# Feed-forward of a two-layer decoder step: sums over tokens moved ahead of the norm's root, other buffers for the first down operands, low parts spread over two slots, the old residual loaded row by row

## The chip, the cores and the metric

The kernel runs on one core of one Trainium2 chip. The metric is device time in microseconds for one execution; lower is better. The engines work side by side, each through its own instructions in order: TensorE (PE, with weight loads as PEld), VectorE (DVE), ScalarE (ACT), GpSimd (POOL), and SyncE (SP), which issues the transfers between HBM and on-chip memory. They meet only at semaphores.

## The reference, cut to what matters

The program computes a two-layer decoder over 1024 prompt tokens and 64 sample tokens, 1088 columns in all, with 1024 features. Each layer has an attention part (its outputs, caches and state are written too), and then the part that the change is in:

```python
hf = rmsnorm(x, prm['g_pre_ffn'][i])
f = jnp.square(jax.nn.relu(hf @ prm['w_ff1'][i])) @ prm['w_ff2'][i]
x = x + rmsnorm(f, prm['g_post_ffn'][i])
gate = jax.nn.sigmoid(rmsnorm(x, prm['g_ple'][i]) @ prm['w_ple_gate'][i])
x = x + (p[i] @ prm['w_ple'][i]) * gate
```

`w_ff1` is 1024 x 4096 and `w_ff2` 4096 x 1024, all in float32.

## The kernel before, in words

**Precision.** Every float32 operand is split into a rounded high part (fp32r) and the low part that is left, and a product is three matmul passes: high x high, low x high, high x low. ScalarE makes high parts of activations, VectorE the low ones; GpSimd makes both for weights.

**Slots.** The feed-forward weights come in 32 slots of 1 MB: up slots 0 to 15 (256 columns of `w_ff1` each), down slots 16 to 31 (512 x 512 of `w_ff2` each). Up slots 0 and 1 are plain. The 30 others go through seven block products in place of eight (M1, M2, M6, M5, M7, M3, M4, in this order, `PRODUCTS`), each of 24 matmuls of 272 columns (`product`, line 1385). Two down slots make one block (`down_block`): the first of the two (s = 0) and the second (s = 1) use the same seven right operands. There are eight blocks in a layer.

**Weights.** SyncE refills two raw buffers in turn (`feed_ff(u, par)`, `load_slot`, line 414). The refill of slot u waits on `w_made` until GpSimd has split slot u - 2. GpSimd (`split_products`) forms sums of a slot's quarters and splits them into one ring, `w_ring`; each area of it is overwritten only when the product that reads it is done in the slot before (`room(nth)`), so the last split, M4's, waits for the seventh product of the slot ahead.

**Hidden activations.** For each up slot VectorE and ScalarE take the products out of PSUM, apply the relu with the norm's root `rs2`, square, and form four mixtures (`mixtures`, lines 2604 to 2607). SyncE stores the seven operands of the slot to HBM (`store_hid`). In the down part it loads them again, 544 KB for each operand and block (`load_hid(b, j)`, line 686), into two buffers HID_RAW in `tmp`, by j % 2. ScalarE rounds operand j (`op_highs`, line 1916), VectorE subtracts (`op_lows`, line 2666, counted in `op_made`), and the load of operand j waits until j - 1 operands of the block are made. All seven operands of block b + 1 are made while the second slot of block b runs: low j follows accumulation j (`accumulate`, lines 2719 to 2723, counted in `acc_made`).

**Order on TensorE.** PSUM holds two products. Product j of a slot waits for the accumulation of product j - 2, also over the edge between slots: the second product of a slot waits for the seventh accumulation of the slot before. In a block's first slot each product waits for its operand as well.

**The start.** Before the fast up slots, VectorE forms sums and differences of the activations' halves (`raw_t`, line 2618) and their low parts (`lows_of_t`, line 2625), and takes the four quarters of the second plain slot (`taken`, line 2631). ScalarE scales four half-rows of XA ahead of it (line 1895), after x_keep has been stored (`x_out`).

**The old residual.** After the down part x_keep is added to the result. It is loaded as one transfer (line 727) into `xd_late`. Copies of cache parts that are outputs (`copy_batch(n, part)`, from HBM to HBM) are put into SyncE's order between the loads.

Of the kernel before, what the change touches and what calls it, by code (L numbers as in the profile page):

```python
# [15 lines left out]
F32 = mybir.dt.float32  # L16
# [109 lines left out]
def build(nc, a):  # L126
# [17 lines left out]
    with ExitStack() as ctx:  # L144
# [118 lines left out]
        hid_out, hid_in = (sem("hid_out0"), sem("hid_out1")), (sem("hid_in0"), sem("hid_in1"))  # L263
# [12 lines left out]


# [21 lines left out]
        HID_RAW = [TMP[:, b, 0:PADS] for b in range(2)]  # L299
# [99 lines left out]
        def _(sp):  # L399
# [220 lines left out]
            for layer in range(2):  # L620
# [62 lines left out]
                def load_hid(b, j):  # L683

                    src = hid[bass.ds(b * 2, 2), :, HID_AT[PRODUCTS[j]], :].rearrange("s p n -> p s n")
                    sp.dma_start(HID_RAW[j % 2].rearrange("p (s n) -> p s n", s=2), src).then_inc(hid_in[j % 2], 16)

# [11 lines left out]
                store_hid(14, 0)  # L699
                feed_ff(17, 1)  # L700
# [43 lines left out]
                xin.add(16)  # L744
# [751 lines left out]
        def _(act):  # L1496
# [272 lines left out]
            for layer in range(2):  # L1769
# [100 lines left out]
                log_of_sums(1)  # L1870
                log_of_sums(2)
# [21 lines left out]
                act.wait_ge(x_out, X_OUT[layer])  # L1893
                for k in range(4):
# [1051 lines left out]
```

## Time and profile before

| | before |
|---|---|
| median of 3 runs | 3467.28 us (3464.98 to 3468.36) |
| profiled execution | 3472.45 us |
| its span, first to last instruction | 3470.7 us |
| TensorE busy (matmul) | 3137.5 us, 90% |
| VectorE, GpSimd, ScalarE busy | 52%, 46%, 30% |
| mean granted TensorE clock | 0.951 of 2.4 GHz |

The span is one execution on the chip, taken by the profiler; the runs are taken without it. A matmul's end is modelled, so the busy share says that TensorE sets the pace, not that it is at its peak. Idle time in brackets is the time in which the engine did nothing before the entry, with the instruction that ended it. SPq is SyncE's queue of transfers.

### The profile page before, as it was taken

How to read it: one execution, taken by the hardware profiler on the slowest of the kernel's cores; microseconds unless marked ns; L12 is line 12 of the kernel's file. 1: busy time of each engine (PE TensorE's matmuls, PEld its weight loads, DVE VectorE, ACT ScalarE, POOL GpSimd, SP SyncE). 2: the span in 40 equal slices, each digit the busy share in tenths (PEclk: the TensorE clock that was granted, in tenths of full speed). 3: DMA queues.
4: the chain of work that ended last, by engine and by line, in shares of the span. 5: the costliest groups of instructions: out<-in, count | busy, mean ns of one | idle time of the engine just before them, and what ended most of it. 6: DMA issues, size and time to landing. Idle time of an engine off the chain costs nothing.

```text
span 3470.7 us, 57005 instructions
## 1 busy us (share of the span) xinstructions
PE 3137.5 (90%) x22561; PEld 2992.8 (86%) x22561; DVE 1810.9 (52%) x2207; ACT 1056.0 (30%) x2112; POOL 1590.9 (46%) x946
## 2 busy tenths in 40 slices
PE   5999999995799899989998999897988998799988
PEld 4998998983598799989998899787978997799978
DVE  7625013034644755566766551573375555576654
ACT  3107035062143422221113430692252222111151
POOL 2220220210011599978996222100237998799821
PEclk8999999987799999999999999997999999899999
DMA  2321320348621245557554021002124555644311
GB/s 102 111 85 45 119 88 23 125 149 317 276 93 54 102 171 200 193 177 255 179 182 148 25 101 37 30 0 85 37 99 166 200 197 191 219 138 143 118 37 64
DMA packets 137369, 440.97 MB, mean 127 GB/s; under 512 B 21049, under 2 KB 40697, under 8 KB 114041
## 3 DMA queue, kind: packets, MB, share of 16 engines
q1 hardware_dynamic: 137224, 438.97, 35.6%
q8 instruction: 100, 1.64, 0.2%
q14 instruction: 45, 0.36, 0.0%
HBM read 327.37 MB, written 169.98 MB: 143 GB/s over the span
## 4 chain that ended last, share of the span: by engine, by line
PE 66%; DVE 15%; DMA 7%; ACT 6%; issue 4%; SPq 1%; ACTq 0%; DVEq 0%
PE psum L1385 25%; PE psum L977 21%; PE psum L1002 7%; DMA tmp<-hid 4%; PE psum L915 3%; PE psum L1049 3%; DVE tq L2666 3%; PE psum L1074 2%; PE psum L949 2%; DVE xa L2723 1%; DMA v_sb<-in_v_seen 1%; PE psum L1060 1%; DVE xa L2618 1%; DVE rs L2042 1%; ACT pr L1588 1%
## 5 line engine op out<-in xcount | busy, mean ns | idle before, releaser
L791 POOL CAST w_hi<-w_raw 128x2048 fp32r<-128x2048 f32 x49 | 99.6, 2033 | 1596.1 <-PE psum L977 965.6
L1385 PE MATMUL psum<-tq,w_ring 128*128 128x272 f32 x5088 | 664.4, 291 | 64.5 <-DVE xa L2723 34.5
L1385 PEld LDWEIGHTS psum<-tq,w_ring 128*128 128x128 f32 x5088 | 653.0, 190 | 70.0 <-DVE xa L2723 38.0
L1385 PE MATMUL psum<-h_lo,w_ring 128*128 128x272 f32 x3200 | 491.3, 291 | 16.3 <-DVE xa L2723 12.5
L799 POOL TENSOR_TENSOR w_ring<-w_raw,w_ring 128x1024 fp32r<-128x1024 f32 x240 | 467.5, 1948 | 19.2
L1385 PEld LDWEIGHTS psum<-h_lo,w_ring 128*128 128x128 f32 x3200 | 438.5, 191 | 22.7 <-DVE xa L2723 17.6
L2723 DVE TENSOR_TENSOR xa<-xa,psum 128x1088 f32<-128x1088 f32 x208 | 266.5, 1281 | 170.7 <-PE psum L1385 169.7
L2167 DVE TENSOR_TENSOR sm<-psum,mask 128x512 f32<-128x512 f32 (+1 forms) x160 | 94.4, 590 | 462.8 <-PE psum L1049 458.5
L1385 PE MATMUL psum<-h_hi,w_ring 128*128 128x272 f32 x1792 | 303.5, 292 | 30.2 <-ACT xa L1933 16.1
L977 PE MATMUL psum<-h_hi,w_hi 128*128 128x364 f32 x1392 | 309.3, 331 | 5.5 <-DVE h_lo L2032 5.5
L798 POOL CAST w_ring<-w_raw 128x1024 fp32r<-128x1024 f32 x240 | 262.5, 1094 | 109.3 <-PE psum L1385 78.8
L1385 PEld LDWEIGHTS psum<-h_hi,w_ring 128*128 128x128 f32 x1792 | 257.9, 192 | 31.6 <-ACT xa L1933 16.6
L977 PE MATMUL psum<-h_lo,w_hi 128*128 128x364 f32 x1104 | 245.4, 331 | 5.5 <-DVE h_hi L2072 5.5
L977 PEld LDWEIGHTS psum<-h_hi,w_hi 128*128 128x128 f32 x1392 | 244.3, 190 | 5.9 <-DVE h_lo L2032 5.7
L792 POOL TENSOR_TENSOR w_lo<-w_raw,w_hi 128x2048 fp32r<-128x2048 f32 x49 | 235.8, 4812 | 3.9
L1916 ACT ACTIVATE tq<-tmp 128x1088 fp32r<-128x1088 f32 x64 | 71.4, 1115 | 467.8 <-PE psum L1385 277.0
L1002 PE MATMUL psum<-w_hi,h_hi 128*128 128x256 f32 x648 | 185.5, 286 | 20.9 <-DVE h_lo L2032 19.2
L977 PEld LDWEIGHTS psum<-h_lo,w_hi 128*128 128x128 f32 x1104 | 192.5, 189 | 6.2 <-DVE h_hi L2072 5.8
L977 PE MATMUL psum<-h_hi,w_lo 128*128 128x364 f32 x864 | 191.7, 330 | 0.0
L1002 PE MATMUL psum<-w_hi,h_lo 128*128 128x256 f32 x648 | 184.2, 284 | 0.0
L2666 DVE TENSOR_TENSOR tq<-tmp,tq 128x1088 fp32r<-128x1088 f32 x64 | 129.7, 2028 | 71.9 <-ACT tq L1916 71.8
L1002 PE MATMUL psum<-w_lo,h_hi 128*128 128x256 f32 x576 | 163.7, 284 | 0.0
(365 smaller groups left out, 5902.2 us busy)
## 6 DMA issues: line engine op xcount, KB each, us to landing
w_raw<-in_wall SPq DMA_DIRECT2D x109, 1024.0 KB, 5.0
tmp<-hid SPq DMA_DIRECT2D x112, 544.0 KB, 3.8
kt_sb<-in_kt_seen SPq DMA_DIRECT2D x8, 2304.0 KB, 11.7
hid<-tmp SPq DMA_DIRECT2D x16, 1088.0 KB, 4.2
hid<-rs SPq DMA_DIRECT2D x32, 544.0 KB, 5.1
hid<-xa SPq DMA_DIRECT2D x16, 1088.0 KB, 4.2
va<-in_v_seen SPq DMA_DIRECT2D x8, 1152.0 KB, 12.8
v_sb<-in_v_seen SPq DMA_DIRECT2D x8, 1152.0 KB, 13.9
```

Source lines behind the costliest of these rows:

```text
L791: step(pool.tensor_copy(high[:, 0:n], raw[:, 0:n]))
L792: pool.tensor_tensor(low[:, 0:n], raw[:, 0:n], high[:, 0:n].bitcast(F32), ALU.subtract).then_inc(split, 1)
L798: step(pool.tensor_copy(hi, src))
L799: return pool.tensor_tensor(lo, src, hi.bitcast(F32), ALU.subtract)
L915: mm = pe.matmul(UNIT[m][:, c, :], w[:, kc, m * P:m * P + P], x[:, kc, c * CH:(c + 1) * CH], start=kc == 0 and w is WH and x is XH, stop=k ...
L977: mm = pe.matmul(UNIT[s][:, c, :], w[:, kc, cols], x[:, kc, c * CH:(c + 1) * CH], start=first, stop=last)
L1002: mm = pe.matmul(psum[:, 3 * s + c, 0:256], x[:, kc], w[:, kc, :], start=kc == 0 and x is XH and w is WH, stop=kc == KC - 1 and x is XL)
L1049: mm = pe.matmul(psum[:, k % 2, hh * 256:hh * 256 + nk * P], staged[:, h, :], K[:, kt], start=True, stop=True)
L1385: mm = pe.matmul(psum[:, bank + 2 * m + c, 0:QUARTER], w[:, kc, m * P:m * P + P], x[:, kc, c * QUARTER:(c + 1) * QUARTER], start=fresh and ...
L2167: dve.tensor_tensor(out, psum[:, k % 2, :].rearrange("p (h c) -> p h c", h=2)[:, :, 0:nk * P], m.unsqueeze(1).broadcast_to([P, 2, nk * P]) ...
L2666: dve.tensor_tensor(DOWN_FLAT[j][1], HID_RAW[j % 2], DOWN_FLAT[j][0].bitcast(F32), ALU.subtract).then_inc(op_made, 1)
L2723: ins = dve.tensor_tensor(out, out, src, ALU.subtract if name in ("M5", "M3") else ALU.add)
```

## The change

Six edits, in both layers:

- At the start ScalarE scales its four half-rows ahead of the second and third `log_of_sums` and the root; VectorE does eight `raw_t` ahead of the two relus that need the root, and the first `mixtures` after the first four low parts. The last plain quarter is taken one batch later.
- HID_RAW has five buffers: two in `tmp`, one in `rs2`, two in XA rows 4 to 7. `raw_at` says which operand goes where, with another order for block 0.
- Block 0's operands 0 and 1 are loaded after slot 16's refill and the store of slot 13, its operands 2 and 3 after the store of slot 14. Its last mixtures move into the first accumulations.
- Low parts of M3 and M4 are made in the first slot of the next block (`here`), the five others in the second slot, those of M5 and M7 one accumulation later (`next_slot`).
- For every further block, SyncE issues operands 0, 1 and 6 ahead and 2 to 5 in `rest_of_block`, with the refills and copies put between them.
- The old residual is loaded in eight transfers, one row of XDL each (`load_old`), and two groups of copies stand at other places.

```diff
-        HID_RAW = [TMP[:, b, 0:PADS] for b in range(2)]
+        HID_RAW = [TMP[:, b, 0:PADS].rearrange("p (s n) -> p s n", s=2) for b in range(2)] \
+            + [rs2[:, 0:PADS].rearrange("p (s n) -> p s n", s=2), XA[:, 4:6, first], XA[:, 6:8, first]]
+        def raw_at(j, first_block):
+            return (3, 4, 0, 1, 3, 4, 0)[j] if first_block else (0, 1, 0, 1, 0, 1, 2)[j]
...
                 feed_ff(16, 0)
-                store_hid(14, 0)
-                feed_ff(17, 1)
+                sp.wait_ge(tq_made, 16 * layer + 16)
                 sp.wait_ge(hid_out[0], houts[0].at)
                 sp.wait_ge(hid_out[1], houts[1].at)
                 load_hid(0, 0)
                 load_hid(0, 1)
-                for j in range(2, 6):
-                    sp.wait_ge(op_made, ops.at + j - 1)
+                copy_batch(6, 0)
+                store_hid(14, 0)
+                feed_ff(17, 1)
+                sp.wait_ge(hid_out[0], houts[0].at)
+                load_hid(0, 2)
+                load_hid(0, 3)
+                for j in range(4, 7):
+                    sp.wait_ge(op_made, ops.at + j - 3)
                     load_hid(0, j)
+                store_hid(15, 1)
                 feed_ff(18, 0)
-                store_hid(15, 1)
-                sp.wait_ge(op_made, ops.at + 5)
-                load_hid(0, 6)
+                sp.wait_ge(prod, prods.add(N_UP))
+                sp.wait_ge(x_out, xout.at)
+                def load_old(m):
+                    sp.dma_start(XDL[:, bass.ds(m, 1), :], x_keep[:, bass.ds(m, 1), :]).then_inc(x_in, 16)
+                load_old(6)
+                load_old(7)
+                feed_ff(19, 1)
                 sp.wait_ge(hid_out[1], houts[1].at)
-                def block_loads(b, u):
-                    sp.wait_ge(op_made, ops.add(7))
-                    load_hid(b, 0)
-                    load_hid(b, 1)
-                    feed_ff(u, 1)
-                    for j in range(2, 7):
+                sp.wait_ge(op_made, ops.add(7))
+                for j in (0, 1, 6):
+                    load_hid(1, j)
+                def rest_of_block(b, between=lambda: None):
+                    for j in range(2, 6):
                         sp.wait_ge(op_made, ops.at + j - 1)
                         load_hid(b, j)
-                block_loads(1, 19)
-                sp.wait_ge(prod, prods.add(N_UP))
-                sp.wait_ge(x_out, xout.at)
-                sp.dma_start(XDL, x_keep).then_inc(x_in, 16)
-                copy_batch(6, 0)
+                        if j == 3:
+                            between()
+                with turns(sp, 6, {wmd: 10, ops: 7, stored: n_copies[1]}) as i:
+                    rest_of_block(i + 1, lambda: feed_ff(i * 2 + 20, 0))
+                    load_old(i)
+                    copy_batch(i, 1)
+                    sp.wait_ge(op_made, ops.at + 5)
+                    load_hid(i + 2, 0)
+                    feed_ff(i * 2 + 21, 1)
+                    sp.wait_ge(op_made, ops.at + 6)
+                    load_hid(i + 2, 1)
+                    sp.wait_ge(op_made, ops.add(7))
+                    load_hid(i + 2, 6)
+                rest_of_block(7)
+                ops.add(7)
                 copy_batch(7, 0)
-                with turns(sp, 6, {wmd: 10, ops: 7, stored: n_copies[1]}) as i:
-                    feed_ff(i * 2 + 20, 0)
-                    block_loads(i + 2, i * 2 + 21)
-                    copy_batch(i, 1)
-                ops.add(7)
                 copy_batch(6, 1)
                 copy_batch(7, 1)
...
                 log_of_sums(1)
+                act.wait_ge(sq_made, squ.at)
+                act.wait_ge(x_out, X_OUT[layer])
+                for k in range(4):
+                    act.activation(XA[:, k, second], XA[:, k, second], ACT.Copy, scale=G[:, layer, 2, k:k + 1]).then_inc(b12_made, 1)
                 log_of_sums(2)
                 inverse_root(rs2)
...
+                    squared(Y[1][1], relu_made, rel.add())
+                    squared(Y[0][1], relu_made, rel.add())
                     if last_slot:
                         op_highs((2, 3))
-                    squared(Y[1][1], relu_made, rel.add())
-                    squared(Y[0][1], relu_made, rel.add())
                     squared(Y[1][0], up_added, upa.add(4))
...
-                for m in range(2):
-                    u.wait(dve, m == 1)
-                    dve.scalar_tensor_tensor(chunked(TMP[:, m, :]), UNIT[m], 0.0, chunked(rs2), ALU.max, ALU.mult).then_inc(free[m], 1)
-                    u.free[m].add()
-                mixtures(0, squares=2)
...
                     raw_t(XA[:, k, second], XA[:, 4 + k, second], 4 + k, 0, XA[:, k, second], ALU.subtract)
+                for m in range(2):
+                    u.wait(dve, m == 1)
+                    dve.scalar_tensor_tensor(chunked(TMP[:, m, :]), UNIT[m], 0.0, chunked(rs2), ALU.max, ALU.mult).then_inc(free[m], 1)
+                    u.free[m].add()
                 for k in range(4):
                     dve.wait_ge(tq_raw, raws.at - 3)
                     raw_t(XA[:, 4 + k, second], XA[:, 4 + k, second], 4 + k, 0, XA[:, k, first], ALU.add)
                 lows_of_t(TQ2L, XA[:, 4:8, second], TQ2H)
+                mixtures(0, squares=2)
...
                 taken(2)
                 lows_of_t(TQ3L, XA[:, 0:4, second], TQ3H)
+                taken(3)
                 lows_of_t(TQ4L, XA[:, 4:8, first], TQ4H)
...
-                    if last_slot:
-                        op_lows((2, 3))
...
-                    stored(1 - par)
-                    mixtures(par)
+                    if last_slot:
+                        op_lows((2, 3))
+                    else:
+                        stored(1 - par)
+                        mixtures(par)
...
-                op_lows((4,))
-                accumulate(0, True, {0: lambda: op_lows((5,)), 1: lambda: op_lows((6,))})
-                every = {j: (lambda j=j: op_lows((j,))) for j in range(7)}
-                accumulate(1, True, every)
+                def lows_behind(at, first_block=False):
+                    return {n: (lambda j=j: op_lows((j,), first_block)) for n, j in at.items()}
+                def last_mixtures():
+                    stored(0)
+                    mixtures(1)
+                    hout[1].add(48)
+                accumulate(0, True, {**lows_behind({0: 4, 1: 5, 3: 6}, True), 2: last_mixtures})
                 dve.wait_ge(hid_out[1], hout[1].at)
+                here, next_slot = {1: 5, 3: 6}, {0: 0, 1: 1, 2: 2, 4: 3, 5: 4}
+                accumulate(1, True, lows_behind(next_slot))
                 step(dve.memset(rs[:, :], 0.0))
                 with turns(dve, 6, {prd: 14, acc: 14, oph: 7}):
-                    accumulate(0, False)
-                    accumulate(1, False, every)
-                accumulate(0, False)
+                    accumulate(0, False, lows_behind(here))
+                    accumulate(1, False, lows_behind(next_slot))
+                accumulate(0, False, lows_behind(here))
```

## Rows read from the trace of the kernel before

**Rows 1.** Timeline of TensorE, entries with idle time ahead, both layers' feed-forward.

```profile
1191.22 1.28 PE L1385 MATMUL psum<-h_hi,w_ring 128*128 128x272 f32 x4 [5.94 <-DVE xa L2631]
...
1212.23 4.58 PE L1385 MATMUL psum<-tq,w_ring 128*128 128x272 f32 x24 [5.98 <-ACT tmp L1929]
...
1497.93 1.28 PE L1385 MATMUL psum<-h_hi,w_ring 128*128 128x272 f32 x4 [7.61 <-ACT xa L1933]
...
1876.26 4.79 PE L1385 MATMUL psum<-h_lo,w_ring 128*128 128x272 f32 x24 [2.56 <-DVE xa L2723]
...
2597.93 1.27 PE L1385 MATMUL psum<-h_hi,w_ring 128*128 128x272 f32 x4 [6.10 <-DVE xa L2631]
...
3022.26 5.67 PE L1385 MATMUL psum<-tq,w_ring 128*128 128x272 f32 x24 [17.43 <-DVE xa L2723]
...
3303.48 4.79 PE L1385 MATMUL psum<-h_lo,w_ring 128*128 128x272 f32 x24 [2.48 <-DVE xa L2723]
```

**Rows 2.** Chain of waits, in order of time: start us, us, what.

```profile
1658.39 21.36 PE psum L1385 x168
```

**Rows 3.** Timeline of TensorE in one down block of layer 0.

```profile
1613.66 9.32 PE L1385 MATMUL psum<-tq,w_ring 128*128 128x272 f32 x72 [1.21 <-DVE xa L2723]
...
1631.82 12.22 PE L1385 MATMUL psum<-tq,w_ring 128*128 128x272 f32 x96
...
1654.00 3.18 PE L1385 MATMUL psum<-tq,w_ring 128*128 128x272 f32 x24
...
1658.39 9.32 PE L1385 MATMUL psum<-tq,w_ring 128*128 128x272 f32 x72 [1.21 <-DVE xa L2723]
```

**Rows 4.** Timeline of VectorE in the second slot of that block.

```profile
1639.47 3.41 DVE L2666 TENSOR_TENSOR tq<-tmp,tq 128x1088 fp32r<-128x1088 f32 x1
...
1644.00 1.28 DVE L2666 TENSOR_TENSOR tq<-tmp,tq 128x1088 fp32r<-128x1088 f32 x1
...
1654.75 2.40 DVE L2666 TENSOR_TENSOR h_lo<-tmp,h_lo 128x1088 fp32r<-128x1088 f32 x1 [0.94 <-ACT h_lo L1916]
```

**Rows 5.** SyncE's waits, 1460 to 1900 us: total us, times, longest.

```profile
SPq L414 <- POOL w_ring L799: 166.4, 15, 21.1
```

**Rows 6.** Timeline of SyncE's queue in that block.

```profile
1634.67 0.35 SPq L414 DMA_DIRECT2D w_raw<-in_wall  x1
...
1638.52 14.62 SPq L686 DMA_DIRECT2D tmp<-hid  x5
...
1659.16 0.35 SPq L414 DMA_DIRECT2D w_raw<-in_wall  x1
...
1660.30 0.97 SPq L686 DMA_DIRECT2D tmp<-hid  x2
```

**Rows 7.** Timeline of VectorE at the start of layer 0's feed-forward.

```profile
1163.32 2.50 DVE L2612 SCALAR_TENSOR_TENSOR tmp<-psum,sq 128x1092 f32<-128x1092 f32 x2 [12.32 <-ACT sq L1515]
...
1172.13 9.46 DVE L2618 SCALAR_TENSOR_TENSOR xa<-xa,param 128x544 f32<-128x544 f32 x12
...
1184.06 5.72 DVE L2618 SCALAR_TENSOR_TENSOR xa<-xa,param 128x544 f32<-128x544 f32 x4
```

**Rows 8.** Transfers: count, KB each, us from issue to landing (last: issued 1660.30).

```profile
x_keep<-xa SPq DMA_DIRECT2D x1, 1456.0 KB, 6.8
...
tmp<-hid SPq DMA_DIRECT2D x112, 544.0 KB, 3.8
...
tmp<-hid SPq DMA_DIRECT2D x1, 544.0 KB, 7.2
```

**Rows 9.** Timeline of ScalarE at the start of layer 0's feed-forward.

```profile
1166.87 2.65 ACT L1895 ACTIVATE xa<-xa,param 128x544 f32<-128x544 f32 x4
```

**Rows 10.** The page's groups: busy us, mean ns of one, idle before.

```profile
L2723 DVE TENSOR_TENSOR xa<-xa,psum 128x1088 f32<-128x1088 f32 x208 | 266.5, 1281 | 170.7 <-PE psum L1385 169.7
...
L1916 ACT ACTIVATE tq<-tmp 128x1088 fp32r<-128x1088 f32 x64 | 71.4, 1115 | 467.8 <-PE psum L1385 277.0
```

**Rows 11.** Stretch of 4.80 us: PE, PEld, DVE, ACT, POOL busy, then PEclk.

```profile
3022.20:3027.00 4.80, 4.74 (x21) 4.74 (x22) 4.80 (x4) 1.11 (x1) 4.64 (x3) 0.50 0.45 123
```

More of the change, by code:

```diff
@@ L262, in build @@
             sem("up_copied"), sem("up_added"), sem("relu_made"), sem("hid_made"), sem("hid_mixed"))
-        hid_out, hid_in = (sem("hid_out0"), sem("hid_out1")), (sem("hid_in0"), sem("hid_in1"))
+        hid_out, hid_in = (sem("hid_out0"), sem("hid_out1")), tuple(sem(f"hid_in{k}") for k in range(5))
         op_high, op_made, acc_made = sem("op_high"), sem("op_made"), sem("acc_made")
@@ L275, in build, with halved @@
         TQ3 = tiles(tq3, KC)
+        def halved(ap):
+            return ap.rearrange("p (s n) -> p s n", s=2)
         def quarters(ap):
@@ L685, in load_hid @@
                     src = hid[bass.ds(b * 2, 2), :, HID_AT[PRODUCTS[j]], :].rearrange("s p n -> p s n")
-                    sp.dma_start(HID_RAW[j % 2].rearrange("p (s n) -> p s n", s=2), src).then_inc(hid_in[j % 2], 16)
+                    at = raw_at(j, isinstance(b, int) and b == 0)
+                    sp.dma_start(HID_RAW[at], src).then_inc(hid_in[at], 16)
                 feed_ff(2, 0)
@@ L743, in _ @@
                 fed[0] = W_GATE[layer]
-                xin.add(16)
+                xin.add(128)
                 xm.add(24)
@@ L1891, in squared @@
                     act.activation(q, q, ACT.Square).then_inc(hid_made, 1)
-                act.wait_ge(x_out, X_OUT[layer])
-                for k in range(4):
-                    act.activation(XA[:, k, second], XA[:, k, second], ACT.Copy, scale=G[:, layer, 2, k:k + 1]).then_inc(b12_made, 1)
                 raw_t, made_t = 16 * layer, 16 * layer
@@ L1910, in highs_of_t4, with op_highs @@
                     highs_of_t(TQ4H, XA[:, 4:8, first], tq_raw, raw_t + 12)
-                def op_highs(js):
+                def op_highs(js, first_block=True):
                     for j in js:
-                        act.wait_ge(hid_in[j % 2], hin[j % 2].add(16))
-                        act.activation(DOWN_FLAT[j][0], HID_RAW[j % 2], ACT.Copy).then_inc(op_high, 1)
+                        at = raw_at(j, first_block)
+                        act.wait_ge(hid_in[at], hin[at].add(16))
+                        act.activation(halved(DOWN_FLAT[j][0]), HID_RAW[at], ACT.Copy).then_inc(op_high, 1)
                 def up_fast(par, first_slot=False, last_slot=False):
@@ L1956, in next_highs @@
                         act.wait_ge(prod, prd.at + 7 + j + 1)
-                        op_highs((j,))
+                        op_highs((j,), False)
                     prd.add(14)
-                with turns(act, 7, {prd: 14, hin[0]: 64, hin[1]: 48}):
+                with turns(act, 7, {prd: 14, hin[0]: 48, hin[1]: 48, hin[2]: 16}):
                     next_highs()
@@ L2076, in residual @@
             def residual(layer, kind, X, high_, low_, tail):
-                dve.wait_ge(x_in, xin.add(16))
+                dve.wait_ge(x_in, xin.add(16 if X is XD else 128))
                 def cut(i):
@@ L2627, in taken @@
                 def taken(n):
-                    for i, j, bank in ((1, 1, 6), (0, 0, 0), (0, 1, 2), (1, 0, 4))[n:n + 2]:
+                    for i, j, bank in ((1, 1, 6), (0, 0, 0), (0, 1, 2), (1, 0, 4))[n:n + (1 if n > 1 else 2)]:
                         dve.wait_ge(*((full, u.full.add()) if n == 0 or (i, j) == (0, 1) else (slot_done, u.done.add())))
@@ L2660, in _, with op_lows @@
                 mixtures(1)
-                def op_lows(js):
+                def op_lows(js, first_block=True):
                     for j in js:
                         dve.wait_ge(op_high, oph.add())
-                        dve.tensor_tensor(DOWN_FLAT[j][1], HID_RAW[j % 2], DOWN_FLAT[j][0].bitcast(F32), ALU.subtract).then_inc(op_made, 1)
+                        dve.tensor_tensor(halved(DOWN_FLAT[j][1]), HID_RAW[raw_at(j, first_block)], halved(DOWN_FLAT[j][0]).bitcast(F32),
+                                          ALU.subtract).then_inc(op_made, 1)
                 def up_fast(par, last_slot=False):
@@ L2701, in _ @@
                 up_fast(1, last_slot=True)
-                hout[1].add(48)
                 def quad(hs, i, j):
```

2 lines of the change are left out of this document (removed).

## Prediction

> **What bounds the kernel now.** I read the page first: by the table above TensorE is busy for 90% of the span, so time is gained or lost only where TensorE waits or slows. The change touches only the feed-forward, which runs twice. The timeline of TensorE, cut to entries with idle time ahead of them, shows its waits there [rows 1]. The chain of waits then gives the unit of work: seven products in a row, 168 matmuls, take 21.36 us when nothing holds them [rows 2]. That is one weight slot, 3.05 us a product. Line 1385 runs 30 such slots in each layer (14 up, 16 down), 640.8 us.
>
> In layer 0 TensorE is done with the two plain up slots 5.94 us before 1191.22, at 1185.28, and with line 1385 at 1876.26 + 4.79 = 1881.05 [rows 1]: 695.8 us, so 55.0 are lost. In layer 1 it is 2591.83 to 3308.27 [rows 1]: 716.4 us, 75.6 lost. The sum to beat is 130.6 us. The reader should see in rows 1 where it lies: at the start (waits of 5.94 and 5.98), at the last up slot (7.61), in layer 1 at the third down block (17.43), and at the end (2.56). The down blocks lose a little each: the first matmul after the wait comes at 1613.66 and again at 1658.39 [rows 3], a period of 44.73 against 42.72.
>
> I call a down block's two slots A and B; S is the moment TensorE begins slot B, T the moment it ends it. In the block of rows 3, S is 1631.82 and T is 1654.00. During slot B the seven right operands of the next block are made one after another: a load of 544 KB, ScalarE's rounding (line 1916), VectorE's subtraction (line 2666, the "low"), with an accumulation (line 2723) for each product between the lows. The second product of slot A must wait for the accumulation of slot B's seventh product; that one stood behind a low that began at 1654.75, had waited 0.94 for ScalarE, and took 2.40 [rows 4]; TensorE went on at 1658.39 [rows 3].
>
> The last view is SyncE's queue with what it waits for. A weight buffer is refilled (line 414) only when GpSimd has split the slot two before; these waits are 166.4 us in the stretch of layer 0 [rows 5]. By the code GpSimd's last split of a slot needs the seventh product of the slot ahead of it, so a refill cannot leave before that slot ends. Rows 6 show it: refills at 1634.67, 2.85 after S, and at 1659.16, 5.16 after T. On this the forecast rests.
>
> **What the change takes away.** (a) Start. Now VectorE idles 12.32 us until the root, then does relus, mixtures and twelve sums in turn [rows 7], and TensorE's fifth product begins at 1212.23 instead of 1185.28 + 4 x 3.05 = 1197.5. That is 14.7 late, and the first 24 matmuls take 4.58 instead of 3.18 [rows 1, 3]: 16.1 us. After: ScalarE's four scalings wait for the last third of x_keep. It is issued before VectorE falls idle at 1163.32 - 12.32 = 1151.0 and lands in 6.8 [rows 7, 8], by 1157.8. The scalings take 0.66 each [rows 9], so eight sums of 0.79 (9.46 for twelve) run from 1158.5 to 1164.8, 6.3 us that lie in the idle time. The relus (2.50) end at 1167.3, four more sums at 1170.5, four lows, half as wide as those of 1.28 in rows 4, at 1173.1. The first mixtures take 2.6 (four such instructions) to 6.3 (all that lies between relus and sums now), the last four sums 3.2 to 5.72 [rows 7], two plain quarters 1.4: 1179.7 to 1186.4, with TensorE due at 1185.28. So the wait of 5.94 is nearly gone. Twelve lows, two quarters, the second mixtures, then sum, relu, square and copy remain in front of the fifth product: 7.8 to 11, 1.4, 2.6 to 6.3, 2.7 to 3.0. It comes between its due time and 1208; I take 1203.1, 5.6 late, with 1.4 for the slow start 7 us (bounds 1 and 12).
>
> (b) Last up slot. The copy that frees the sixth product stands behind two roundings on ScalarE, for which the 7.61 waits [rows 1]; their data now land only after the store of slot 14. In XA rows 4 to 7 they are there early, and two roundings of 1.12 [rows 10] fit in the 3.05 of a product. The 7.61 goes; 0.5 stays (0 to 2).
>
> (c) First down block. Slot A holds five lows and the last mixtures between its accumulations. At 1.28 an accumulation [rows 10], 1.28 to 3.41 a low [rows 4] and 2.6 to 6.3 the mixtures, accumulations four and five come 0 to 3.5 late each: 3 us (0 to 7). Slot B is worse: its operands 0, 1 and 6 are loaded behind the refill of slot 19, which leaves 2.85 after S. Load S + 4.0, landed about S + 9.5, rounded S + 10.65, low S + 12 to 14; accumulation two ends at S + 13.3 to 15.4, where product four is due at 9.15. With product five and the slow matmuls this costs 9.5 (5 to 13). Sum 12.5 (5 to 20).
>
> (d) Old residual by rows, copies moved. Now ten copies of layer 1 stand ahead of a refill and two loads, and the 17.43 follows [rows 1]. One group of five goes ahead of the last up slots, one behind the last block, and rows of 546 KB replace one load of 4368 KB. The wait goes. The moved copies cost nothing where they are: at the first place SyncE would next wait for mixtures, at the second for weights. Without that cover it is a few us, once a layer.
>
> (e) Lows over two slots. Slot B holds five lows instead of seven; those of M3 and M4 come after accumulations two and four of the next slot A, due at its sixth and seventh product. Alone this would take the 2.0 us off each block.
>
> **What it adds.** (f) In the loop, rest_of_block issues loads 2 and 3, then feed_ff(20 + 2i), then loads 4 and 5. That refill needs slot B's seventh product, so load 4 cannot leave before T + 2.85. Now loads 2 to 6 all leave within slot B, from 1638.52 to 1653.1 [rows 6]. Behind the refill are queued loads 4 and 5; behind load 4, ScalarE's rounding 4 and VectorE's low 4, which the new order puts behind accumulation six and **ahead of accumulation seven**; and for accumulation seven waits the second product of the next slot A.
>
> Step by step: refill T + 2.85; load 4 1.14 later, as from 1659.16 to 1660.30 [rows 6], T + 3.99. A load lands in 3.8 as a rule and in 7.2 right behind a refill and a copy [rows 8]; here it is behind a refill alone, so I take 5.5: T + 9.5. Rounding 1.15 with its signal, T + 10.65. Low 1.3, with GpSimd done: T + 11.95. Accumulation 1.3: T + 13.25. The product is due at T + 3.05: a wait of 10.2. After such a wait the granted clock is at its lower level, 0.50 or 1.2 GHz [rows 11]: 24 matmuls took 4.58 after 5.98 us and 5.67 after 17.43, against 3.18 [rows 1, 3]; 1.8 on top. So 12.0 us a boundary (9.9 with a landing of 3.8 and 1.4 for the clock; 17.4 with the refill at T + 5.16 as now, 7.2, a longer low and 2.5). There are six in each layer (i = 0 to 5), 72 us; ahead of the last block no refill stands between the loads.
>
> (g) Load 1 of the block after stands behind the odd refill, 2.85 after S: issued S + 4.0, landed S + 9.5, rounded S + 10.65, low 2.0 (1.28 to 3.41), accumulation three ends at S + 14. The fifth product is due at S + 12.2: 1.8 late, with a part of the clock 3 (0.5 to 6). Six in each layer, 18.
>
> (h) The end keeps its 2.56 and 4.79 - 3.18 = 1.6 [rows 1, 3]: 4.2.
>
> The Trainium skill, page "SBUF — State Buffer", section "SBUF: two separate sides", says that a VectorE instruction with two SBUF inputs and a GpSimd one that reads SBUF lock each other out for a whole instruction. The trace agrees in that one low takes 1.28 and another 3.41 [rows 4]. By the rule low 4 would stay short beside an idle GpSimd; held as the one at 1639.47 was, it would be 2.1 longer, 25 us over twelve boundaries.
>
> **The sum.** Lost after, in each layer: 7 + 0.5 + 12.5 + 72 + 18 + 4.2 = 114.2; twice that, 228.4, against 130.6: **98 us slower**. The profiled execution took 3472.45, 1.75 above its span and 5.2 above the median of the runs shown; the difference goes on the median: 3467.28 + 98 = 3565 us. What decides is the pair (f) and (g), 15 us a block. With x for the pair, 24.2 + 6x = 65.3 gives x = 6.9: there the change would break even.
>
> **Rivals.** R1, faster: the refill does not hold load 4, because GpSimd's last split comes before slot B's end, or low 4 is not where I read it. All else in the change speaks for it, as it takes waits away; against it speak the refills of rows 6 and the order in the code. Then (f) goes, (g) is 2 in all and (c) 5: 18.7 a layer, 37.4, which is 93 less than now: 3374 us. It decides if load 4 leaves before T.
>
> R2, about even: the hold is there but costs half, 6 to 8 us for the pair, say because load 4 lands almost with the refill and the clock does not fall. For it speaks that landings of 3.8 are the common ones; against it, that my low bounds still make 9.9 + 0.5. 3455 to 3490 us.
>
> R3, slower still: GpSimd stays behind as it was at 1659.16, loads land in 7.2, and slot B loses 6: 17.4 + 6 a block, 164.6 a layer, 199 more than now: 3666 us. For it: both are rows of now; against: GpSimd's lag came while seven lows ran beside it, and there VectorE would idle.
>
> **Chances.** Forecast 0.75, R1 0.08, R2 0.07, R3 0.10. The measurement can tell about 0.2%, 7 us. R2 splits into 0.02 faster, 0.02 same, 0.03 slower. Faster 0.10, same 0.02, slower 0.88. The forecast's own bounds, not all taken at once, are 3505 to 3640; with the near edges of R2 and R3 the range is 3500 to 3640.
>
> **What would show it.** For (f): in SyncE's timeline a refill between a block's loads 3 and 4, 2.5 to 5 us after slot B's end; VectorE idle ahead of low 4; TensorE idle about 10 us once a block, then 24 matmuls slower than 3.18, six times a layer, and not ahead of the last block; a block period of 54 to 62. For (a): the fifth product 12 to 21 us after the plain slots' end. For (b): no wait over 2 us in the last up slot. For (d): no wait of 17. The forecast is wrong if load 4 leaves before the slot ends, or if the wait at the boundary is under 5 us.

## The result and the profile after

The changed kernel takes 3595.76 us (median of 4 runs, 3587.07 to 3598.17) against 3467.51 for the kernel before beside it: ratio 1.0362, 95% interval 1.0349 to 1.0375. It is slower by 128 us; 98 were forecast, and 3595.76 lies in the range of 3500 to 3640. The profiled execution spans 3593.9 us, 123.2 more than before. TensorE is busy for 88% of it, at a mean granted clock of 0.936.

The first reading is one block of layer 0, the one of [rows 3] moved on: TensorE's timeline, then SyncE's queue, ScalarE, VectorE and GpSimd over the same stretch. Lines 1414, 425, 698, 1947, 2698 and 2756 are the 1385, 414, 686, 1916, 2666 and 2723 of before.

```profile
1596.76 12.22 PE L1414 MATMUL psum<-tq,w_ring 128*128 128x272 f32 x96
1610.44 9.28 PE L1414 MATMUL psum<-h_lo,w_ring 128*128 128x272 f32 x72 [1.46 <-DVE xa L2756]
1619.56 3.18 PE L1414 MATMUL psum<-tq,w_ring 128*128 128x272 f32 x24
1632.42 10.64 PE L1414 MATMUL psum<-tq,w_ring 128*128 128x272 f32 x72 [9.68 <-DVE xa L2756]
```

```profile
1599.62 0.34 SPq L425 DMA_DIRECT2D w_raw<-in_wall  x1
1600.22 0.37 SPq L698 DMA_DIRECT2D tmp<-hid  x1
...
1622.42 0.35 SPq L425 DMA_DIRECT2D w_raw<-in_wall  x1
1623.02 0.99 SPq L698 DMA_DIRECT2D tmp<-hid  x2
```

```profile
1605.85 1.11 ACT L1947 ACTIVATE tq<-tmp 128x1088 fp32r<-128x1088 f32 x1 [4.67 <-DMA tmp<-hid]
...
1628.74 1.11 ACT L1947 ACTIVATE h_lo<-tmp 128x1088 fp32r<-128x1088 f32 x1 [14.67 <-DMA tmp<-hid]
...
1606.99 2.20 DVE L2698 TENSOR_TENSOR tq<-tmp,tq 128x1088 fp32r<-128x1088 f32 x1 [2.49 <-ACT tq L1947]
...
1629.88 1.29 DVE L2698 TENSOR_TENSOR h_lo<-tmp,h_lo 128x1088 fp32r<-128x1088 f32 x1 [11.74 <-ACT h_lo L1947]
1631.09 2.60 DVE L2756 TENSOR_TENSOR xa<-xa,psum 128x1088 f32<-128x1088 f32 x2
...
1637.18 1.04 POOL L827 CAST w_ring<-w_raw 128x1024 fp32r<-128x1024 f32 x1 [12.28 <-PE psum L1414]
```

Here S is 1596.76 and T is 1619.56. The refill leaves at T + 2.86, load 4 right behind it at T + 3.46, ScalarE rounds it from T + 9.18, low 4 starts at T + 10.32, and the two accumulations that wait behind it at T + 11.53. The second product of the next slot A begins at T + 12.86. The same pattern, smaller, is at S: refill S + 2.86, load 1 S + 3.46, low 1 at S + 10.23, the fifth product 1.46 late. The boundary wait stands six times in each layer (9.5 to 9.8), not ahead of the last block. The windows of two such blocks show a period of 56.00 where [rows 3] had 44.73, and GpSimd busy for 39.3 of it.

```profile
1576.40:1632.40 56.00, 44.88 (x336) 44.21 (x336) 31.15 (x22) 7.67 (x7) 39.27 (x28) 0.90 0.42 154
1632.40:1688.40 56.00, 44.90 (x339) 44.24 (x340) 30.84 (x22) 7.68 (x7) 39.26 (x28) 0.93 0.43 160
```

Cut at the same TensorE entries in both traces, the 123 us lie as follows (after less before, us). The side features are the products `p[i] @ w_ple`, which come right behind the feed-forward. The last column is the forecast's term for the part, less what the kernel before lost there.

| stage | layer 0 | layer 1 | forecast, one layer |
|---|---|---|---|
| ahead of the feed-forward | 2.3 | 0.2 | 0 |
| start, to the fifth product of the first fast slot | 6.6 | 3.3 | 7 less 16.1 and 19.3: -9 and -12 |
| up slots, to the first product of block 0 | -8.8 | -10.3 | 0.5 - 7.6 = -7.1 |
| block 0 | 2.0 | 17.5 | 12.5 less 12.9 and 11.1: 0 and 1 |
| blocks 1 to 6 | 64.7 | 48.5 | 90 less 12, and less 17.4 too in layer 1: 78 and 61 |
| last block, to the side features | -1.8 | -1.0 | -2 |

The parts sum to the 123 us of the spans, and the forecasts to its 98 within 3. Two lines carry the surprise: the start, which was to gain and lost, and block 0 of layer 1. The next views are of the start of layer 0: ScalarE, VectorE and TensorE.

```profile
1158.09 2.67 ACT L1903 ACTIVATE xa<-xa,param 128x544 f32<-128x544 f32 x4 [3.94 <-DMA x_keep<-xa]
...
1164.74 11.79 DVE L2643 SCALAR_TENSOR_TENSOR xa<-xa,param 128x544 f32<-128x544 f32 x8 [12.33 <-ACT sq L1544]
1176.46 2.48 DVE L2668 SCALAR_TENSOR_TENSOR tmp<-psum,sq 128x1092 f32<-128x1092 f32 x2
...
1204.17 6.80 DVE L2650 TENSOR_TENSOR h_lo<-xa,h_hi 128x544 fp32r<-128x544 f32 x4 [3.49 <-ACT h_hi L1919]
...
1179.09 0.79 PE L1434 MATMUL psum<-h_hi,w_hi 128*128 128x272 f32 x2 [10.42 <-DVE tmp L2668]
...
1221.19 5.34 PE L1414 MATMUL psum<-tq,w_ring 128*128 128x272 f32 x24 [9.24 <-ACT tmp L1960]
```

ScalarE has scaled by 1160.8, as forecast. The eight sums still begin at 1164.74, and what ended VectorE's idle time is the root (line 1544): they are not ahead of it. They take 1.47 each, and the relus that free two PSUM banks now come behind them, at 1176.46 in place of 1163.32 [rows 7]. A wait of 10.42 in the plain slot is new. The last views are of block 0 in layer 1: SyncE (with the same store in layer 0 as its first line), ScalarE and TensorE.

```profile
1492.83 0.40 SPq L687 DMA_DIRECT2D hid<-tmp  x1
...
2955.04 1.25 SPq L438 DMA_DIRECT2D out_oks<-in_kt_seen  x1
...
2963.96 9.37 SPq L687 DMA_DIRECT2D hid<-tmp  x1
...
2986.43 0.90 SPq L698 DMA_DIRECT2D tmp<-hid  x2
...
2990.91 1.11 ACT L1947 ACTIVATE tq<-tmp 128x1088 fp32r<-128x1088 f32 x1 [16.45 <-DMA tmp<-hid]
...
2998.33 8.89 PE L1414 MATMUL psum<-tq,w_ring 128*128 128x272 f32 x48 [15.97 <-DVE xa L2752]
```

The moved copies (line 438) leave just ahead of the store of slot 14. That store took 9.37 to be issued (0.40 in layer 0), loads 2 and 3 of block 0 left at 2986.43, and TensorE lost 15.97 for them. The 17.43 of [rows 1] is gone, and no wait over 1.4 stands in the last up slot.

### The profile page after: what moved, and what is told of

Same layout as the page of the kernel before. It is cut to its first block, busy times and chain, and to the rows that moved or that the text cites. A ratio compares the mean times of both kernels' runs of the same rounds, so it can differ in the third digit from the quotient of the medians.

```text
span 3593.9 us, 57059 instructions
## 1 busy us (share of the span) xinstructions
PE 3153.5 (88%) x22561; PEld 3012.8 (84%) x22561; DVE 1791.9 (50%) x2207; ACT 1053.1 (29%) x2112; POOL 1558.7 (43%) x946
## 4 chain that ended last, share of the span: by engine, by line
PE 63%; DVE 10%; POOL 8%; DMA 7%; ACT 5%; issue 4%; SPq 1%; DVEq 0%; ACTq 0%; POOLq 0%
PE psum L1414 22%; PE psum L1006 20%; PE psum L1031 6%; POOL w_ring L828 4%; DMA tmp<-hid 4%; PE psum L944 3%; PE psum L1078 3%; POOL w_ring L827 2%; PE psum L1103 2%; PE psum L978 2%; DMA v_sb<-in_v_seen 1%; PE psum L1434 1%; DVE xa L2756 1%; PE psum L1089 1%; ACT pr L1617 1%
## 5 line engine op out<-in xcount | busy, mean ns | idle before, releaser
L1414 PE MATMUL psum<-tq,w_ring 128*128 128x272 f32 x5088 | 688.1, 297 | 162.7 <-DVE xa L2756 106.7
L1414 PEld LDWEIGHTS psum<-tq,w_ring 128*128 128x128 f32 x5088 | 677.7, 197 | 167.2 <-DVE xa L2756 99.0
L828 POOL TENSOR_TENSOR w_ring<-w_raw,w_ring 128x1024 fp32r<-128x1024 f32 x240 | 478.2, 1993 | 19.2
L827 POOL CAST w_ring<-w_raw 128x1024 fp32r<-128x1024 f32 x240 | 245.3, 1022 | 275.1 <-PE psum L1414 220.6
L1575 ACT ACTIVATE xa<-psum 128x1092 f32 (+1 forms) x36 | 39.0, 1083 | 397.7 <-PE psum L1006 397.7
## 6 DMA issues: line engine op xcount, KB each, us to landing
kt_sb<-in_kt_seen SPq DMA_DIRECT2D x8, 2304.0 KB, 12.3
va<-in_v_seen SPq DMA_DIRECT2D x8, 1152.0 KB, 13.3
```

What stands on the lines that cost most here:

```text
L827: step(pool.tensor_copy(hi, src))
L828: return pool.tensor_tensor(lo, src, hi.bitcast(F32), ALU.subtract)
L1414: mm = pe.matmul(psum[:, bank + 2 * m + c, 0:QUARTER], w[:, kc, m * P:m * P + P], x[:, kc, c * QUARTER:(c + 1) * QUARTER], start=fresh and ...
```

## The experiments

**Both refills behind the loads.** Against the changed kernel, only SyncE's order; the refill of slot 19 moves likewise behind block 1's loads 0, 1 and 6:

```diff
-                    rest_of_block(i + 1, lambda: feed_ff(i * 2 + 20, 0))
+                    rest_of_block(i + 1)
+                    feed_ff(i * 2 + 20, 0)
...
                     load_hid(i + 2, 0)
-                    feed_ff(i * 2 + 21, 1)
...
                     load_hid(i + 2, 6)
+                    feed_ff(i * 2 + 21, 1)
```

> Edit: both refills of a turn are issued behind the loads that they stood in front of (even one behind load 5, odd one behind load 6, slot 19's behind block 1's loads 0, 1 and 6). Theory (f and g: a refill that must wait for the end of a slot holds the loads behind it, and low 4 holds accumulation seven): loads 1 and 4 leave when their buffer is free, the wait of 9.7 at each boundary falls under 1.5, the 1.5 in slot B goes, a block takes 43 to 44.5 in place of 56.0, 12 x 12.5 = 150 less: 3435 to 3455. Rival (the loads land late by themselves, for traffic or for VectorE and GpSimd in each other's way): the wait stays over 5, and the time stays over 3520.

Measured: 3432.67 us, 163 less than the changed kernel, and 0.9898 of the kernel before (0.9877 to 0.992). SyncE's queue and TensorE in one block:

```profile
1622.27 12.88 SPq L698 DMA_DIRECT2D tmp<-hid  x4
1643.09 0.34 SPq L425 DMA_DIRECT2D w_raw<-in_wall  x1
...
1615.86 12.22 PE L1413 MATMUL psum<-tq,w_ring 128*128 128x272 f32 x96
1627.92 9.17 PE L1413 MATMUL psum<-h_lo,w_ring 128*128 128x272 f32 x72
1636.92 12.22 PE L1413 MATMUL psum<-tq,w_ring 128*128 128x272 f32 x96
```

Loads 2 to 5 leave within slot B, the refill behind them, and TensorE goes over the boundary at 1636.92 without a wait. The boundary waits are gone; those of block 0 (5.2 in layer 0, 16.4 in layer 1) and some of 1.2 to 2.6 in later blocks remain. The theory holds, though the time is 2 us below its range.

**Only the even refill.** The first changed place above alone; the refills of slot 19 and of the odd slots stay where the change put them.

> Edit: only the even refill (slot 20 + 2i) is moved, behind loads 4 and 5; the odd one stays ahead of load 1. Theory: the boundary wait of 9.7 and its slow matmuls go (f, 11.4 a block), the 1.5 in slot B and its slow matmuls stay (g, 1.5 to 2.5): 12 x 11.4 = 137 less than after, 3450 to 3470, and 10 to 30 above the kernel with both moved. Rival (f and g share one cause, the odd refill's lateness being carried over): little is won by moving one, over 3530.

Measured: 3452.24 us, ratio 0.9947 (0.9926 to 0.9967). So (f) is 143.5 us, 12.0 a boundary. Of the 19.6 between the two kernels only a part is (g): blocks 1 to 6 take 44.42 here on the mean and 43.22 with both refills moved, 1.2 a block or 14.4 in all, and the two blocks 0, in which slot 19's refill moves too, differ by 7.4. Blocks 1 to 6 of this kernel still have the 1.46 in slot B.

**Low 4 in the next slot.** SyncE's order stays as changed; VectorE's moves:

```diff
-                here, next_slot = {1: 5, 3: 6}, {0: 0, 1: 1, 2: 2, 4: 3, 5: 4}
+                here, next_slot = {2: 4, 3: 5, 4: 6}, {0: 0, 1: 1, 2: 2, 4: 3}
```

> Edit: SyncE's order is left as it is in the changed kernel; VectorE makes low 4 in the next slot A, behind its third accumulation, with lows 5 and 6 one accumulation later. Theory (load 4 is as late as before, but nothing but accumulation seven's place behind low 4 makes TensorE wait): load 4 still leaves at about T + 3.5, low 4 ends at about T + 12, where product five is due at T + 12.2; the boundary wait falls under 1.5 and up to 2 appears at the fifth product of slot A; 3450 to 3485. Rival (TensorE waits for the late load itself, wherever low 4 stands): the wait only moves into slot A and stays 6 or more, over 3540.

Measured: 3469.86 us, level with the kernel before (1.0001, 0.999 to 1.0012). SyncE's queue, VectorE and TensorE, in a block whose slot B ends at 1605.66:

```profile
1608.52 0.34 SPq L425 DMA_DIRECT2D w_raw<-in_wall  x1
1609.12 0.99 SPq L698 DMA_DIRECT2D tmp<-hid  x2
...
1616.21 1.83 DVE L2698 TENSOR_TENSOR h_lo<-tmp,h_lo 128x1088 fp32r<-128x1088 f32 x1
...
1605.66 12.22 PE L1414 MATMUL psum<-tq,w_ring 128*128 128x272 f32 x96
1618.17 9.28 PE L1414 MATMUL psum<-h_lo,w_ring 128*128 128x272 f32 x72 [0.28 <-DVE h_lo L2698]
```

The load is as late as in the changed kernel, T + 3.46, low 4 ends at T + 12.38, and TensorE pays 0.28 in place of 9.68. So the late load by itself was not the cost; that accumulation seven stood behind it was.

**The refill one load later**, between loads 4 and 5 (`if j == 4` for `if j == 3`).

> Edit: one thing against the changed kernel: the even refill is issued between loads 4 and 5 in place of between 3 and 4. Theory (a refill costs what the first load behind it holds up): load 4 leaves inside slot B and accumulation seven is on time; load 5 takes over the lateness, is rounded at T + 9.2 and subtracted by T + 11.6, and low 5 stands ahead of accumulation three of the next slot A, for which the fifth product waits, due at T + 12.2: 0.5 to 2 in place of 9.7. 12 x 10.4 less than after, 3460 to 3485. Rival (the refill and the load behind it are late by the same amount wherever they stand, and TensorE pays): over 3540.

Measured: 3480.62 us, 115 less than the changed kernel: one place in a queue, 9.6 us a block. It is 28 above the kernel with that refill behind load 5. VectorE and TensorE, slot B ending at about 1606.1:

```profile
1617.50 1.29 DVE L2698 TENSOR_TENSOR h_lo<-tmp,h_lo 128x1088 fp32r<-128x1088 f32 x1 [3.56 <-ACT h_lo L1947]
...
1620.05 9.29 PE L1414 MATMUL psum<-h_lo,w_ring 128*128 128x272 f32 x72 [1.49 <-DVE xa L2756]
```

Low 5 has taken low 4's place, ready at T + 12.7, with 1.49 at the fifth product.

**The root's wait behind the sums.** In the changed kernel, `residual` ends with a wait for the root (`inverse()`), ahead of everything that follows on VectorE:

```diff
-                inverse()
+                if kind == 3:
+                    inverse()
...
+                inverse()
                 for m in range(2):
                     u.wait(dve, m == 1)
```

> Edit: VectorE's wait for the root, which ends the residual's function, is taken from there and put directly ahead of the two relus, so that the eight sums really stand ahead of it. Theory (this wait is why the sums began at 1164.74 and not at 1158.8): eight sums of 1.47 run from 1158.8 to 1170.6, the relus end at 1173.1 in place of 1178.9, the wait of 10.4 ahead of the second plain quarter falls to about 4.6, and the fifth product comes 4 to 6 sooner in each layer: 8 to 12 less than after, 3584 to 3588. Rival (the fifth product hangs on ScalarE's fourth batch of roundings and the copy behind it, not on the sums): under 3 less, 3592 to 3599.

Measured: 3584.45 us, 11.3 less. VectorE, then TensorE, at the start of layer 0:

```profile
1154.78 12.78 DVE L2644 SCALAR_TENSOR_TENSOR xa<-xa,param 128x544 f32<-128x544 f32 x8 [6.30 <-ACT xa L1903]
1167.48 2.48 DVE L2670 SCALAR_TENSOR_TENSOR tmp<-psum,sq 128x1092 f32<-128x1092 f32 x2
...
1170.11 0.79 PE L1434 MATMUL psum<-h_hi,w_hi 128*128 128x272 f32 x2 [5.41 <-DVE tmp L2670]
```

VectorE's idle time is 6.30 in place of 12.33, and TensorE's wait 5.41 in place of 10.42. But the eight sums take 1.60 each. The stretch from TensorE's last wait ahead of the feed-forward (6.8 us long) to the fifth product falls from 100.9 and 100.4 us in the two layers to 96.3 and 95.3.

**Copies last.** Both refills behind the loads, and the copies that stood ahead of the store of slot 14 moved to the layer's end, behind the two side loads. The three groups that already stood at the layer's end, ahead of those loads, go behind them too, so this run changes two things:

```diff
-                copy_batch(6, 0)
                 store_hid(14, 0)
...
                 load_slot(w_raw, SLOT, W_PLE[layer], raw_in)
+                copy_batch(6, 0)
+                copy_batch(7, 0)
+                copy_batch(6, 1)
+                copy_batch(7, 1)
```

> Edit: as the kernel with both refills behind the loads, and the group of copies that the change put ahead of the store of slot 14 stands at the end of the layer, there behind the two loads for the side features. Theory (in layer 1 ten copies in a row hold the store of slot 14, which took 9.4 to be issued, and with it loads 2 and 3 of block 0): layer 1's wait of 16.4 at the first down slot falls under 2, layer 0, with four copies there, gains at most 1, and the side features' wait of 8.2 falls to about 5.5 in each layer: 18 to 26 less, 3405 to 3415. Rival (loads 2 and 3 are late for the store and the refill of slot 17 by themselves): the 16.4 stays over 8, 3418 to 3430.

Measured: 3430.44 us, 2.2 less than without it: a miss, and by its time alone at the rival's edge. The mechanism is there, in SyncE's queue of layer 1:

```profile
2882.04 0.39 SPq L687 DMA_DIRECT2D hid<-tmp  x1
...
2893.48 0.91 SPq L698 DMA_DIRECT2D tmp<-hid  x2
```

The store takes 0.39 again and the 16.4 is gone, yet smaller waits (3.09, 4.62) took part of its place: block 0 of layer 1 fell from 67.95 to 56.61, layer 1's feed-forward gained 8.9 and layer 0's 1.4. The rest went behind it: the copies now lie between the side loads and the gate loads, and from the first side feature to the gate layer 0 takes 87.3 us (81.0 without). The tail after layer 1's side features grew by 4.6. The side features' wait stayed at 8.2 in layer 1 and fell to 5.2 in layer 0.

**Start, two ways**, both on the kernel with the copies last. First the wait for the root and the two relus between the first four sums and the next four:

> Edit: as the kernel with the copies last, and at the start VectorE's wait for the root stands, with the two relus, between the first four sums and the next four. Theory (what the start costs is the order on VectorE: first relus as early as the root allows, no idle time ahead of it): the relus end at 1167.5 by the clock of the profiled changed kernel in place of 1178.9, the wait of 10.4 ahead of the second plain quarter goes to 0 to 1.5, and the fifth product comes 6 to 10 sooner in each layer: 12 to 20 less than the kernel with the copies last, 3390 to 3400. Rival (the fifth product hangs on VectorE's whole work ahead of it, so that only idle time counts): the gain is the 5 us of the wait for the root alone, 8 to 11 in all.

Then the start's edit undone, in the order of the kernel before:

> Edit: as the kernel with the copies last, with the start's edit undone (relus, mixtures and sums in the order of the kernel before, scalings behind the squares). Theory (the start's edit as made costs 6.6 in layer 0 and 3.3 in layer 1, as the two traces show between the same two products): 8 to 12 less than the kernel with the copies last, about 3398 to 3404. Rival (the fifth product is a wash and the difference of the two traces came from the neighbours): within 4.

Measured: 3418.22 and 3417.38 us, 12 and 13 less; the ranges in us were missed, as they were counted from a time of the kernel with the copies last that had itself been missed. To the fifth product it takes 100.9 and 101.8 us in the two layers with the copies last; 95.6 and 96.4 with the relus between; 93.2 and 94.0 with the start undone. The fifth product came 5 sooner with the relus between, where 6 to 10 were expected: next to the 96.3 and 95.3 of the kernel with only the root's wait moved, the relus' earlier place added nothing, as the rival had it. Undoing the start gave a little more than the 8 to 12 expected.

The old order is no slower, though VectorE idles 12.3 us in it. But its 93.2 and 94.0 are not its only value: in the ten stretches of the five kernels that have the old order, six take 93.2 to 94.2 us and four 96.2 to 97.1. VectorE's last four lows ahead of the fifth product make the difference. Here they are in layers 0 and 1 of the kernel before:

```profile
1200.02 2.62 DVE L2625 TENSOR_TENSOR h_lo<-xa,h_hi 128x544 fp32r<-128x544 f32 x4
...
2606.74 6.75 DVE L2625 TENSOR_TENSOR h_lo<-xa,h_hi 128x544 fp32r<-128x544 f32 x4
```

They take 2.6 in the six and 6.75 in the four, where GpSimd's splits run beside them. In three of the six a GpSimd cast that began beside them took 3.8 in place of 1.2: there GpSimd was the one held up. With the sums early the lows took 6.8 to 7.1 in every kernel, behind a wait of 1.8 to 3.5 for ScalarE's rounding that the old order does not have. So the 1 to 3 us by which the start undone leads lie within what these four lows cost, and the two medians are level.

**Copies behind the gate loads**, on the kernel with the start undone; all four groups, then the two larger ones alone, with the smaller ones back ahead of the side loads. The added lines of the second are:

```diff
                 load_slot(w_raw, SLOT, W_PLE[layer], raw_in)
...
                 fed[0] = W_GATE[layer]
+                feed_to(W_GATE[layer] + 2)
+                copy_batch(6, 0)
+                copy_batch(7, 0)
```

> Edit: as the kernel with both refills behind, the copies last and the start as before, with all four groups of copies at the layer's end now issued behind the second gate load in place of between the side loads and the gate loads. Theory (the 16 us that the copies gave up in layer 1's first block were given back because eight to fourteen copies held the gate loads, 4.6 in each layer): the stretch from the first side feature to the gate is back to 81 from 87 in layer 0, the side features' wait falls under 6, and 9 to 16 us go: 3401 to 3409. Rival (the copies now hold the third gate load, which is used 50 us later): a new wait at the third gate slot, no gain.

> Edit: as the one before, but only the two larger groups stand behind the second gate load; the two smaller ones stand ahead of the side loads, as in the kernel before. Theory: as before, less 0 to 6 for copies that run beside the side loads: 3401 to 3413. If the third gate load is what the copies hold, this one is the faster of the two.

Measured: 3413.97 and 3412.66 us, 3 to 5 less than with the copies between the loads (the runs of the first overlap with those of the kernel without the move); the first missed its range and the second is at the edge of its own. No new wait came at the third gate slot, and the stretch to the gate went from 86.2 to 83.9 in layer 0 and from 85.1 to 79.8 in layer 1, where 81 had been expected in layer 0. But the side features still wait 8.2 and 5.2 without a copy ahead of their loads, so the copies were not the cause of that. The last is the fastest kernel of the study that leaves no work out: 0.9829 of the kernel before (0.9811 to 0.9847).

**Less for GpSimd.** On that kernel, to see what holds it now, GpSimd leaves out one subtraction, so that the down products with M3 are no longer those of the reference:

```diff
-                step(pool.tensor_tensor(q[1], q[0], q[1], ALU.subtract))
+                if u < UP_SLOTS:
+                    step(pool.tensor_tensor(q[1], q[0], q[1], ALU.subtract))
```

> Edit: as the kernel with ten copies behind the gate loads, but GpSimd leaves out one subtraction of 512 columns in each down slot (the second of the two that form M3's left operand, so the down products with M3 are not those of the reference). Theory (with the waits for loads gone, GpSimd's 41.9 us of splits in a block of 43.6 hold the odd refill back and with it load 2; GpSimd's lag at the end of the layer also makes the side features wait 5 to 8): 2.6 to 4 less for GpSimd in a block, the period falls from 43.6 to 42.2 to 42.8, the side features' wait under 4, 15 to 30 less in all, 3383 to 3398. Rival (the period is set by VectorE's lows and accumulations or by the loads themselves): the period stays at 43.4 to 43.8, under 8 less.

Measured: 3395.79 us, 16.9 less. Windows of successive blocks, first of the kernel with ten copies, then of this one (POOL is the fifth busy time):

```profile
1675.87:1718.00 42.13, 42.13 (x338) 42.13 (x337) 30.10 (x22) 7.70 (x7) 40.55 (x28) 1.00 0.58 198
1718.00:1761.08 43.08, 42.41 (x339) 42.20 (x337) 30.50 (x22) 7.69 (x7) 41.42 (x28) 1.00 0.61 210
1761.08:1804.92 43.84, 42.40 (x338) 42.19 (x337) 27.92 (x21) 7.70 (x7) 42.18 (x29) 1.00 0.58 204
```

```profile
1652.46:1695.53 43.07, 42.95 (x336) 42.32 (x336) 33.86 (x21) 7.71 (x7) 37.80 (x27) 1.00 0.59 201
1695.53:1738.61 43.08, 42.94 (x336) 42.31 (x336) 33.86 (x21) 7.72 (x7) 37.80 (x27) 1.00 0.58 202
```

With all its splits GpSimd is busy for 41 to 42 us of a block, and the period grows from 42.13 to 43.84. Without the one subtraction it has 5 us to spare and the period stays at 43.08, a little over the 42.2 to 42.8 expected. Over blocks 1 to 6 that is 0.3 less a block in layer 0 and 0.6 in layer 1, so the blocks hardly got shorter; TensorE is busy for 42.95 of the 43.07, and why its 336 matmuls take more here than the 42.13 above is open. Most of the gain lies elsewhere: 6 us in block 0 of layer 1, and 10 at the side features, which wait 2.0 and 1.4 in place of 8.2 and 5.2. In layer 0 of the two kernels:

```profile
1855.43 1.25 PE L1006 MATMUL psum<-side_hi,w_hi 128*128 128x364 f32 x3 [8.21 <-POOL w_lo L821]
...
1859.56 0.73 PE L1007 MATMUL psum<-side_hi,w_hi 128*128 128x364 f32 x3 [2.02 <-POOL w_lo L821]
```

GpSimd's lag is what they waited for.

## Why the prediction was right, and where it was not

**The pair (f) and (g): right.** The refill between loads 3 and 4 left when it was said to, and each later step came within 0.6 us of its forecast: low 4 done at T + 11.6 (11.95), the second product at T + 12.86 (13.25), a wait of 9.68 (10.2). The slower matmuls cost 10.64 - 9.32 = 1.3 (1.8). Undone on the chip, (f) is worth 12.0 a boundary, the forecast's own figure. (g) was over-sized: 3 a block forecast, 1.2 by the period with both refills moved and 1.7 (44.42 against 42.72) by the one without waits; the wait was 1.46 where 1.8 was forecast, and the matmuls behind it were not slower (9.28 for 72). By the period, both cost 56.0 - 42.7 = 13.3 where 15 were forecast. On low 4's length the rule of the Trainium skill, page "SBUF — State Buffer", section "SBUF: two separate sides", fits: GpSimd stood idle for 12.28 beside it, and it took 1.29, not 3.41.

**(b) and (e): right.** The 7.61 is gone, and with the refills out of the way blocks 1 to 6 take 43.2 on the mean (42.1 to 45.0) in place of 44.73, so that (e) gives 1.5 of its 2.0. The last block, with the end (h), came out 1 to 2 better than before, but a wait of 5.17 for GpSimd's weight parts at the side features of layer 0 is new there and was in no term.

**(a), the start: wrong.** The step that failed is "so eight sums of 0.79 run from 1158.5 to 1164.8, 6.3 us that lie in the idle time". The order of the code was read from the sums on; the wait for the root ends the function before them and stands in front. With it moved, 11.3 of the 128 us are gone. The price failed too: the sums took 1.47, where the 0.79 had been read from a stretch in which GpSimd had stopped. In the trace of before its splits end at 1173.4, 1.2 after the twelve sums begin; in that of after they run from 1160.19 to 1175.3, over the eight sums, and the next four sums, from 1178.87, take 0.72. The twelve lows in front of the fifth product took 12.0 where 7.8 to 11 were forecast, 6.80 of it in the last four, and the wait of 3.49 for ScalarE ahead of those (in the view above) was in no term. The forecast's own sign, the fifth product 12 to 21 us after the plain slots' end, came out at 21.3. So the edit cost 13 us in two layers, by the run without it, where a gain of 21 had been forecast (by the forecast's own terms the early edge of 1179.7 would be 1180.3, which changes nothing).

**(c) and (d): mis-sized in layer 1.** Block 0 lost 57.67 - 42.72 = 15.0 in layer 0 (12.5 forecast, up to 20) and 71.30 - 42.72 = 28.6 in layer 1. The step that failed is "the moved copies cost nothing where they are": the store of slot 14 is next in SyncE's order, and loads 2 and 3 wait for it. Moved away from that place, they gave back 11.3 us of block 0. The 17.43 (it stood in the second slot of the second block, not in the third block, as the prediction had it) went as forecast, and nearly as much came back in block 0.

**The sum.** Blocks 1 to 6 gave 25 us less loss than forecast over both layers; the start 31 more, and block 0 some 18 more, 16 of them in layer 1. With the few us of the other parts, 98 became 123 in the traces and 128 in the medians. That the pair decides was understood; that the total came this near is in part luck, as errors of 25 us one way and some 50 the other stand behind it. R1's time of 3374 was too low for the case that it names: with (f) and (g) undone the kernel takes 3433, since the start, block 0 and GpSimd still hold it.

## What to carry to other kernels

An entry in a queue costs what stands behind it, so when a transfer that must wait is moved past others, follow the first one behind it down to the matmul that needs it; moving this refill by one load was worth 115 us. Work moved into an engine's idle time has to stand ahead of the wait that makes the idle time, so read the code backward from the place to the last wait, the end of the function before included. And price the work by rows from a stretch where the neighbours do what they will do in its new place.

## What the runs showed that was not expected

The idle time of VectorE at the start was worth next to nothing: filled by sums beside GpSimd's splits (1.25 to 1.60 each on the mean of a run of them), the start ended no sooner than in the old order, in which they run later at 0.79. In one and the same order the start moved by 3 us with whether the last four lows or GpSimd were held up.

Copies between HBM buffers, off every path by themselves, cost TensorE time at two of the places where they were tried, through what was queued behind them: a wait of 16 us ahead of a store, 11.3 of which was won back, and 4.6 a layer ahead of the gate loads.

Without waits, 72 matmuls of 272 columns took 9.17 us in some stretches of these kernels and 9.28 to 9.32 in others at the same granted clock of 1.00 (a block of 42.13 against 42.72). What makes the difference was not tried.
